# First x block and first four weight chunks contiguous part by part, most constants behind them, fifteen warm-up matmuls for seven

### Which function is being tuned?

```
h = RMSNorm(x) * norm1_w ;  p = h @ W_in          # 2048 x 1024 @ 1024 x 2816, fp32
qa, ka, va, q, f, i, g = split(p)
A = sliding-window attention (chunks of 64, own and previous chunk; QK norm, partial rotary, sinks)
B = HGRN2: gated linear recurrence over all tokens, from q, f, i, g
x = x + concat(A, B) @ W_out
x = x + SwiGLU(RMSNorm(x))                        # D_FF = 2816
```

### What was edited?

- The host lays the four first chunks out a second time, as `w_first`: each of the 16 parts (128 partitions by 512 floats) lies in one piece in device memory. Before, the rows of a part lay 8 KB apart. The block of x of round 0 likewise becomes `x_first`, one piece for each 128 channels; `xT` keeps the other rounds. The same bytes go to the same places of the core's memory, in parts of the same sizes.
- `n1w`, the weight of the first norm (8 floats in each partition), becomes the first of the constants and is loaded alone, ahead of everything. The other constants are loaded behind the x block, F0 and F1, and ahead of I0 and I1. ScalarE waits for them at its step `rsT` of round 0, VectorE at its step `acc` of round 0, TensorE at its step `ss` of round 0, as before.
- Fifteen warm-up matmuls are run instead of seven.

```
--- before.py
+++ after.py
@@ -56,7 +56,7 @@
 PART = [slice(W_EL // KH * k, W_EL // KH * (k + 1)) for k in range(KH)]
 FIRST_X = ((0, 1), (1, 2), (2, KH), (KH, 6), (6, KT))
 FIRST_X_STARTS = [k0 for k0, _ in FIRST_X]
-WARM_UP = 7
+WARM_UP = 15
 EXP_TABLE = "natural_log_exp_and_others"
 
 
@@ -76,7 +76,7 @@
 N_SLOTS = 10
 
 
-CONST_WIDTH = {"ident": P, "n1w": KT, "gnw": 1, "qk_weight_T": 2, "qk_weight": 2 * ROPE, "sink": N_KV * 4, "lb": 2 * HG,
+CONST_WIDTH = {"n1w": KT, "ident": P, "gnw": 1, "qk_weight_T": 2, "qk_weight": 2 * ROPE, "sink": N_KV * 4, "lb": 2 * HG,
                "rope": (TT + 1) * 2 * ROPE, "penalty": CHUNK}
 FFN_RING = (2, 3, 7, 4, 5, 0, 1, 6)
 for _i, _name in enumerate(FFN_CHUNKS):
@@ -476,7 +476,7 @@
     gu_bank = [st_bank] + misc
 
 
-    consts_in, causal_in = sem("consts_in"), sem("causal_in")
+    n1w_in, consts_in, causal_in = sem("n1w_in"), sem("consts_in"), sem("causal_in")
     w_loaded = [sem(f"w_loaded{s}") for s in range(N_SLOTS)]
     first_w_loaded = {name: [sem(f"{name}_part{k}_loaded") for k in range(KH)] for name in FIRST}
     first_w_hi_ready, first_w_ready = sem("first_w_hi_ready"), sem("first_w_ready")
@@ -564,9 +564,9 @@
             sp.dma_start(w_raw[s][:], dram["w"][CHUNKS.index(name)]).then_inc(w_loaded[s], 16)
 
         def load_part(name, k):
-            sp.dma_start(w_raw[SLOT[name]][:, PART[k]], dram["w"][CHUNKS.index(name), :, PART[k]]).then_inc(first_w_loaded[name][k], 16)
-
-        sp.dma_start(consts[:], dram["consts"]).then_inc(consts_in, 16)
+            sp.dma_start(w_raw[SLOT[name]][:, PART[k]], dram["w_first"][FIRST.index(name), k]).then_inc(first_w_loaded[name][k], 16)
+
+        sp.dma_start(consts[:, 0:KT], dram["consts"][:, 0:KT]).then_inc(n1w_in, 16)
         for step in PLAN:
             kind = step[0]
             if kind == "load":
@@ -575,9 +575,10 @@
                 r, s = step[1], step[1] % 2
                 if r == 0:
                     for part, (k0, k1) in enumerate(FIRST_X):
-                        sp.dma_start(x_raw[s][:, k0:k1, :], dram["xT"][r, :, k0:k1, :]).then_inc(first_x_loaded[part], 16)
+                        sp.dma_start(x_raw[s][:, k0:k1, :], dram["x_first"][k0:k1].rearrange("k p t -> p k t")).then_inc(first_x_loaded[part], 16)
                         for k in range(k0, k1):
                             load_part(FIRST[k // KH], k % KH)
+                    sp.dma_start(consts[:, KT:], dram["consts"][:, KT:]).then_inc(consts_in, 16)
                     for name in FIRST[2:]:
                         for k in range(KH):
                             load_part(name, k)
@@ -587,7 +588,7 @@
                         sp.wait_ge(pj_full, proj_done("I", r - 2))
                     elif r == 2:
                         sp.wait_ge(pj_full, proj_done("G", 0))
-                    sp.dma_start(x_raw[s][:], dram["xT"][r]).then_inc(x_loaded[s], 16)
+                    sp.dma_start(x_raw[s][:], dram["xT"][r - 1]).then_inc(x_loaded[s], 16)
             elif kind == "xmload":
 
                 wait_misc_read(sp, ("pv", TT - 1))
@@ -659,7 +660,7 @@
             table[0] = name
 
         use_table(EXP_TABLE)
-        act.wait_ge(consts_in, 16)
+        act.wait_ge(n1w_in, 16)
         for step in PLAN:
             kind = step[0]
             if kind == "wh":
@@ -692,6 +693,8 @@
                     act.activation(x_hi[s][:, k, :], x_raw[s][:, k, :], ACT.Copy, scale=n1w[:, k:k + 1]).then_inc(x_hi_ready, 1)
             elif kind == "rsT":
                 r = step[1]
+                if r == 0:
+                    act.wait_ge(consts_in, 16)
                 ps = wait_misc(act, step)
                 if r >= 2:
                     wait_proj_read(act, "F" if r > 2 else "G", r - 2, 1)
@@ -1160,7 +1163,7 @@
         def in_chunks(tile):
             return tile[:].rearrange("p h (c s) -> p (h c) s", s=CHUNK)
 
-        dve.wait_ge(consts_in, 16)
+        dve.wait_ge(n1w_in, 16)
         dve.wait_ge(pool_set, 1)
         for step in PLAN:
             kind = step[0]
@@ -1186,6 +1189,8 @@
             elif kind == "acc":
 
                 r = step[1]
+                if r == 0:
+                    dve.wait_ge(consts_in, 16)
                 dve.wait_ge(squared, len(FIRST_X) + r)
                 if r > 0:
                     wait_misc(dve, ("ss", r - 1))
@@ -1503,6 +1508,7 @@
     qk_weight = np.stack([f(q_norm_w)[0], f(k_norm_w)[0]])
     shared = {
         "w": np.stack([chunk(name) for name in CHUNKS]),
+        "w_first": np.stack([chunk(name).reshape(P, KH, -1).transpose(1, 0, 2) for name in FIRST]),
         "causal": causal[:, None, :].astype(np.uint32),
         "n2w": np.broadcast_to(f(norm2_w)[0], (P, D)),
     }
@@ -1522,7 +1528,8 @@
     for core in range(CORES):
         own = {**small, "rope": rope_rows(core * TB), "penalty": np.full((P, CHUNK), NEG if core == 0 else 0.0, np.float32)}
         each.append({
-            "xT": np.stack([turned[core - r] if r <= core else empty for r in range(ROUNDS)]),
+            "x_first": turned[core].transpose(1, 0, 2),
+            "xT": np.stack([turned[core - r] if r <= core else empty for r in range(1, ROUNDS)]),
             "x_own": blocks[core].reshape(TT, P, D).transpose(1, 0, 2),
             "consts": np.concatenate([own[c].reshape(P, -1) for c in CONST_WIDTH], axis=1),
         })
```

### Where does the old version spend its time?

The page is one execution under the profiler, slowest core; times in us unless marked ns, Lnnn a source line. Parts: engine busy times, 40 slices in busy tenths (PEclk is TensorE's granted clock), DMA queues, the critical chain, the costliest instruction groups (busy, mean ns, idle before and its releaser), DMA issues.

```text
span 511.6 us, 7527 instructions; the slowest of 8 cores (506.8 to 511.6 us)
## 1 busy us (share of the span) xinstructions
PE 488.1 (95%) x2986; PEld 431.7 (84%) x2986; DVE 315.7 (62%) x478; ACT 272.0 (53%) x447; POOL 21.5 (4%) x34
## 2 busy tenths in 40 slices
PE   3799999999999999989999999899999999999997
PEld 1788999988898998979899887788888888888885
DVE  1586653689667287954856636766764666556513
ACT  2558543557765273666667742856545354535511
POOL 2200000000000004000000010000000000000000
PEclk9999999999999999998999999999999999999999
DMA  6995445020200202020004575553466436644002
GB/s 91 247 311 193 165 133 197 1 82 1 83 1 1 83 2 82 2 82 1 1 1 149 180 267 180 220 199 118 137 240 243 144 125 228 246 158 165 8 1 82
DMA packets 11554, 62.07 MB, mean 121 GB/s; under 512 B 1280, under 2 KB 1792, under 8 KB 4864
## 3 DMA queue, kind: packets, MB, share of 16 engines
q1 hardware_dynamic: 11520, 61.59, 35.4%
HBM read 60.54 MB, written 1.05 MB: 120 GB/s over the span
## 4 chain that ended last, share of the span: by engine, by line
issue 56%; PE 36%; POOLq 3%; DMA 2%; SPq 1%; DVE 1%; POOL 0%; ACT 0%; DVEq 0%
PE misc L1137 12%; PE misc L1138 6%; PE st_bank L1137 4%; PE pj L878 4%; PE pj L879 4%; PE pj L880 4%; POOLq L618 3%; PE st_bank L1138 2%; DMA x_raw<-xT 2%; SPq L567 1%; DVE x_mid L1445 1%; SPq L578 0%; PE misc L1124 0%; POOL x_sq L628 0%; POOL rs L620 0%
## 5 line engine op out<-in xcount | busy, mean ns | idle before, releaser
L1171 DVE TENSOR_TENSOR w_lo<-w_raw,w_hi 128x2048 fp32r<-128x2048 f32 x44 | 99.6, 2289 | 44.7 <-ACT w_hi L669 44.7
L878 PE MATMUL pj<-x_hi,w_hi 128*128 128x256 f32 x320 | 93.9, 293 | 8.9 <-DVE w_lo L1185 8.8
L1137 PE MATMUL misc<-h_lo_hi,w_hi 128*128 128x512 f32 x264 | 94.1, 398 | 0.0
L879 PE MATMUL pj<-x_lo,w_hi 128*128 128x256 f32 x320 | 91.7, 287 | 0.0
L880 PE MATMUL pj<-x_hi,w_lo 128*128 128x256 f32 x320 | 91.6, 286 | 0.0
L669 ACT ACTIVATE w_hi<-w_raw 128x2048 fp32r<-128x2048 f32 x44 | 82.6, 1907 | 8.2 <-DMA w_raw<-w 8.0
L1138 PE MATMUL misc<-h_lo_hi,w_lo 128*128 128x256 f32 x264 | 74.1, 281 | 0.0
L878 PEld LDWEIGHTS pj<-x_hi,w_hi 128*128 128x128 f32 x320 | 62.6, 196 | 11.5 <-DVE w_lo L1185 10.4
L878 PE MATMUL pj<-w_hi,x_hi 128*128 128x512 f32 (+1 forms) x168 | 64.3, 383 | 1.1 <-DVE f_o L1214 1.1
L880 PE MATMUL pj<-w_hi,x_lo 128*128 128x512 f32 (+1 forms) x168 | 63.0, 375 | 0.0
L879 PE MATMUL pj<-w_lo,x_hi 128*128 128x512 f32 (+1 forms) x168 | 62.9, 374 | 0.0
(11 more groups left out here) (197 smaller groups left out, 732.6 us busy)
## 6 DMA issues: line engine op xcount, KB each, us to landing
w_raw<-w SPq DMA_DIRECT2D x44, 1024.0 KB, 6.5
x_raw<-xT SPq DMA_DIRECT2D x7, 1024.0 KB, 4.9
w_raw<-w SPq DMA_DIRECT2D x16, 256.0 KB, 9.9
x_mid<-x_own SPq DMA_DIRECT2D x1, 1024.0 KB, 5.4
y<-x_mid SPq DMA_DIRECT2D x4, 256.0 KB, 2.1
x_raw<-xT SPq DMA_DIRECT2D x3, 256.0 KB, 9.8
n2w<-n2w SPq DMA_DIRECT2D x1, 512.0 KB, 7.3
x_raw<-xT SPq DMA_DIRECT2D x2, 128.0 KB, 8.0
```

Source lines behind the costliest of these rows:

```text
L878: pe.matmul(to, still[0], moving[0], start=start, stop=False, skip_group_check=True)
L879: pe.matmul(to, still[0], moving[1], start=False, stop=False, skip_group_check=True)
L1137: pe.matmul(to[:], still_hi, h2_both[:, :, k, :], start=(k == 0), stop=False, skip_group_check=True)
L1171: dve.tensor_tensor(w_lo[s][:], w_raw[s][:], w_hi[s][:].bitcast(F32), ALU.subtract).then_inc(w_ready, 1)
```

### What were the times without the change?

| | us |
|---|---|
| median of 3 runs | 528.49 |
| lowest, highest | 513.77, 531.9 |
| the profiled execution's own time | 513.83 |
| its span (slowest core; all cores 506.8 to 511.6) | 511.6 |
| PE busy | 488.1 (95%) |
| DVE busy | 315.7 (62%) |
| ACT busy | 272.0 (53%) |
| DMA queue 1: 61.59 MB | 35.4% of 16 engines |

### What did the forecast say?

TensorE is busy 95% of the span, with load arrival bounding the first 30 us. Gains of 0.7 + 0.8 - 0.3 + 0.8 = 2.0 us, rounded to 2.3, took 513.83 us to 511.5 us, range 508 to 528.

### Faster or slower?

Change in run time: +5.1%.

At its timing the changed kernel took 540.4 us (539.67 to 540.89, 6 runs), the kernel before 530.1 us (513.77 to 531.94, 6 runs). The ratio is 1.0508, with a 95% interval of 1.0482 to 1.0535: slower. It is taken against 513.77 and 514.65 us of the kernel before; against that kernel's median of 530.1 us it would be 1.02. The eight cores of the changed kernel lie far apart, which is where to begin.

What follows compares the result with a forecast made beforehand.

Steps and rivals of the forecast that it cites:

- TensorE's clock was taken as given: Whole kernel: the forecast started from the profiled execution's 513.83 us and had no term for a changed granted clock.
- the contiguous parts: Start loads: contiguous parts may read the 5 MB somewhat quicker; weight pieces stay 2 KB per partition, so only 0.8 us gained.
- its upper bound: Whole kernel: the range reached up to 528 us because two of the three runs before lay above 528.
- The loads set this stretch: First 30 us: TensorE waits for loads and their splits, DMA engines 78 to 98% busy, so arrival sets the time.
- The constants out of the lead: Queue start: constants no longer lead, 0.7 us gained; their return ahead of I0 costs 0.3 us.
- Fifteen warm-ups: First 13 products: fifteen warm-ups could save 1.2 us, part lost waiting for the next weight part; 0.8 us counted.
- The rounding of the sum from 2.0 to 2.3 us: Total gain: the sum of 2.0 us was raised to 2.3 us for fewer later gaps.
- The way to the other side: Start loads: 1 KB x rows, many small pieces and constants amid weights make loads 2 to 3 us later; about 516.5 us.

### Why was the prediction wrong?

The prediction was 511.5 us, a gain of 2.3 us, in a range of 508 to 528 us; 540.4 us was measured, and at a later timing, with a mean granted clock of 0.99 or more on every core, the same kernel took 507 us. It missed in both directions. The step that failed against the 540.4 us is that TensorE's clock was taken as given; against the 507 us it is the term for the contiguous parts.

- **The main cause of the 540 us: TensorE's granted clock, 0.81 for two stretches of about 165 us on the slowest pair of cores.** In the profiled execution cores 2, 3, 6 and 7 ran at 0.81 from 12 to 14 us until about 177 us, and from about 335 us for as long again, and ended at 536 to 538 us. Cores with the second stretch alone ended at 520 to 521 us. In other executions of the same timing cores with neither ended at 501 to 504 us. The prediction had no term for it: it took the clock of the profiled execution before as given. It did let its upper bound be set by the runs of 528 us and more, whose excess over 514 us (14 to 18 us) is about the cost of one stretch, but it didn't ask what a second one would cost.
- **What that cause is not.** The unchanged program took 506.96 us at a second timing, ratio 0.9835 (0.981 to 0.986) to the kernel before, with nearly the same loads and work and no early stretch in its trace. So neither the dense start nor the warm-ups, nor both together, are by themselves enough for it. With TensorE held until F0 was complete and kept busy by 37 warm-ups up to products at full pace there was none either (509.24 us). What remains is the chip, or its condition at the first timing; the two can't be told apart here. At that timing the kernel before had, by its times, at most the excess of one stretch, and the changed kernel had two on some pair of cores six times out of six, by one trace and five sets of mean clocks. At the later timings a pair or die with a mean clock below 0.96 came in 9 of 34 executions of the kernels with the new layout and in 6 of 59 without it. Both point to the change helping to bring such stretches, but the counts are small and it isn't shown, nor by which of its parts: the runs that take it apart fell on chips where the kernel before took 514 to 515 us. What starts an early stretch stays open.
- **A page beside this cause.** The Trainium skill (TensorE: Matmul & The Clock Gate, Seeing it yourself) names a peak-current limiter that takes a whole die to 13/16 of the clock. The level agrees, 0.81 granted; that this limiter is at work here is not shown. The extent doesn't agree in the trace: one pair of cores of a die was at 0.81 for about 165 us while the other pair of the same die ran at 1.00 (cores 2 and 3 beside 0 and 1). The measurement decides. In four later executions, none of them traced, all four cores of one die had a lowered mean clock.
- **The loads set this stretch: right.** The prediction held that arrival bounds the first 30 us; with the quicker loads TensorE had hardly a gap after 10 us.
- **The contiguous parts, put at 0.8 us: mis-sized about tenfold.** With the layout alone the kernel took 506.54 us, ratio 0.9848 (0.9822 to 0.9874), some 7.7 us less than the 514.2 us of the kernel before on the same chip. The argument had been that the pieces of 2 KB per partition stay the same. They did, and yet the rates of the windows from 5, 10 and 15 us rose on the slowest core from 77, 178 and 277 GB/s to 292, 316 and 342, and in the mean of the eight cores from 106, 198 and 295 to 283, 320 and 332. The sign was in the profile before: a DMA share of 75 to 98% beside 77 to 277 GB/s, where a share of 100% went with 335 GB/s from 30 to 40 us:

```profile
5.00:10.00 5.00, 0.81 (x2) 1.00 0.75 77
...
30.00:40.00 10.00, 10.00 (x50) 1.00 1.00 335
```

The DMA engines were busy and moved little, so it was no matter of how many bytes stood ahead in the queue. TensorE's busy time in the first 50 us rose from 37.4 us (3.17 + 6.23 + 9.11 + 10.00 + 8.93) to 44.6 us (4.55 and four times 10.00), which is 7.1 of the 8.0 us between the two spans (511.6 and 503.6 us); in the mean of the eight cores it is 4.9 of 6.4 us. Why rows 8 KB apart are read slower is not shown, nor how much is due to x and how much to the weights, which changed together. The Trainium skill (DMA: Bandwidth & Descriptors, Latency and other measured facts) reports slow copies where the rows of the partitions lie at large power-of-two distances in device memory, and advises padding or a contiguous layout. Its distances are 512 KiB and more, the one here was 8 KB; the direction agrees, and no run here varied the distance.
- **The constants out of the lead, put at a gain of 0.7 us less 0.3 us: wrong in sign.** With that order alone the kernel took 515.66 us, ratio 1.0023 (1.0008 to 1.0038). 4 KB of n1w in front took 2.1 us to land against 3.1 us for all 173.5 KB, so there was 1 us to win at most. x was used 0.2 us sooner on the slowest core, but in the mean of the eight cores the first product started 0.4 us later.
- **Fifteen warm-ups, put at 0.8 us: nothing.** With them alone the ratio was 0.9995 (0.9977 to 1.0013): behind 2 to 4 us of waiting the granted clock fell to 0.5 (1.2 GHz) on six of the eight cores all the same. With the quick loads fifteen and seven were equal, 506.96 and 507.51 us. The first products did start at or near full pace (0.38 to 0.47 us for 0.58), but nothing of that was left at the end.
- **The rounding of the sum from 2.0 to 2.3 us, for fewer later gaps,** rested on no row, and no run took it apart.
- **The way to the other side, later loads and 516.5 us: didn't happen.** With the new layout the first parts of x, in rows of 1 KB, landed in about 4 us on every core where they had taken 5.5 to 8 us.

### What carries over to other kernels?

When the DMA engines show a high busy share beside a low rate, look at how the rows lie in device memory before counting bytes or the order of the queue: a contiguous layout of 5 MB at the start was worth 1.5% of a 514 us kernel. For a kernel on all cores that keeps TensorE busy 95% of the time, read the granted clock of every core in several executions and on more than one timing before a difference is put down to the change; here the same program was 5% slower once (2% against the median of the kernel before) and 1.65% faster later. Try each part of a bundle alone: one of three made the gain, one was worth nothing and one cost 0.2%.

### What was not expected of the hardware?

- In the traced execution at 540 us the 0.81 comes in stretches of nearly one length, 160 to 165 us, whether projections or the feed-forward part run meanwhile, and on pairs of cores (0 and 1, 2 and 3, 4 and 5, 6 and 7) rather than on dies. It isn't always so: in four later executions, two of them of the kernel before (544.67 and 569.46 us), all four cores of one die were low. In one of them, of the changed kernel with seven warm-ups, cores 4 and 5 had a mean clock of 0.81 over the whole kernel, and it took 565.01 us. None of the four is traced.
- At a granted clock of 0.81 the matmuls came 11% slower, not 19%. From 340 to 480 us core 2 recorded 654 of them at the first timing and 737 at 1.00 at the second; 165 us at 11% are 18 us, which is what a stretch cost. Why it isn't 19% is not shown, and some matmul records may be missing on either side. The rows at 1.00:

```profile
340.00:400.00 60.00, 60.00 (x315) 1.00 0.60 180
400.00:480.00 80.00, 80.00 (x422) 1.00 0.49 155
```

- The fall to half clock can come after the idle time that it follows: with fifteen warm-ups and slow loads the first products on the slowest core ran at full pace behind a gap of 3.94 us, and the granted clock was 0.5 only from about 13.0 us on, 1.3 us after the first of them.
- The record of the granted clock can read 1.00 over work at half pace. On the slowest core of the kernel before it does so from 10 to 15 us, yet the first product took 0.58 us. That is what it takes where the record reads 0.50; at full pace it took 0.39 us. The durations of the matmuls are the surer sign.
- The strided loads reached the cores unevenly. In the kernel before the first product started at 10.4 to 11.0 us on cores 0, 2, 4 and 6 and at 11.8 to 12.1 us on cores 1, 3, 5 and 7; with the contiguous layout alone it started at 8.3 to 8.6 us on seven of the eight and at 7.4 us on one.
